# A decoder layer's last stage: spilled rows laid out by tile, more gathers in the U phase, and the final normalisation reordered

## The chip, the cores and the metric

One core of one Trainium2 chip. The metric is device time in microseconds (us) of one execution. A core has TensorE (PE in the profile; PEld is its weight load), VectorE (DVE), ScalarE (ACT), GpSimd (POOL) and SyncE (SP), and 16 DMA engines that all queues share. All data are float32; 128 partitions.

## The reference, cut to what matters

A post-norm layer on 256 tokens of width 2048: mixed attention, cross-attention, then a retrieval layer over 16384 experts. The change touches the last part:

```python
u = exp_u[eidx]; v = exp_v[eidx]                      # 8 heads x 16 experts for each token
a = gelu(einsum('td,thkd->thk', xb, u))
return einsum('thk,thkd->td', gw * a, v)
...
h = layernorm(DN_ALPHA * h + peer(h), ln3_g, ln3_b)   # mean, variance over 2048
```

## The kernel before

**Stages.** Until about 690 us the core does attention and the expert choice. Then comes the U phase: the expert table U passes through as 128 chunks ("units") of 1 MB, each 128 experts. `unit(k)` multiplies it on TensorE with the 144 "dense" tokens (`h2T`, NU = 144); ScalarE applies gelu to the result (`gelu(k)`), which frees its PSUM bank for unit k + 2. The V phase follows: 128 chunks of V, 1 MB each. Every chunk is split on ScalarE into a rounded high part (`split_high`) and on VectorE into the rest (`split_low`), the weights of the chunk likewise (`w_high`, `w_low`), and TensorE multiplies in three passes for the first 128 tokens (`whole_products`, L1065 to L1068, three matmuls for each 512 columns) and two for the next 64 (`rest_products`, L1055 and L1057). Tokens 0 to 191 so pass through the stream of V.

**The gathered tokens.** The other 64 tokens (ND = 192 to 255) are not in the dense product. Their experts are fetched row by row: one "gather" is an indirect DMA of 128 rows of 8 KB (1 MB) into `rows` (3 buffers), issued by GpSimd, and one VectorE instruction over 128x2048. There are 176: 48 of U (`FIRST`) for tokens 144 to 191, which get their U part in this way, 64 of U and 64 of V for the last 64 tokens. VectorE multiplies a gather of U with `hrow`, the tokens' own rows, and sums it (L1825); a gather of V is added into `hrow` (L1831). `hrow` must hold the right tokens for each group: `class_rows(0)` loads 32 rows four times (gathers 0 to 31), `class_rows(1)` 16 rows eight times (gathers 32 to 47), L675 64 rows twice (from gather 48 on). They come from `h_rows`, a copy of the residual that was written to DRAM and has the shape (128, 2, 2048): the two tiles' rows alternate. GpSimd may issue such a load only when the gathers before it are used (`row_used`), and VectorE waits for it (`hrow_landed`) before it uses the next one.

**Quads.** In the first part of the U phase the choice of experts of the dense tokens is turned into gate matrices, four tokens at a time: VectorE makes `one_hots(n)` (L1936, L1939; three buffers), TensorE multiplies them (`quad(n)`, L1022), ScalarE copies the result (L1377, L1378), VectorE multiplies the gates of units already done (`quad_gates`, L1948; `chunk_gates`, L1955). 36 quads lie between the units 27 to 53, one for each 12 of a unit's 16 steps; 12 more later, from unit 94 (`FINISH_AT`). `ga` holds three units' gelu results until `chunk_gates` has used them.

**Order by hand.** VectorE's order is written out. In quad n it does `one_hots(n)`, `quad_gates(n - 1)`, `chunk_gates`, and then as many gathers as `in_quads(n)` says. `IN_CHOICE, IN_QUADS, IN_U = 4, 28, 76` are the numbers of gathers done by the end of the choice, of the 36 quads, and of the U phase; between them they are spread evenly over quads or units (`in_units`), and the other 100 over the V chunks (`in_chunks`). `WGELU_AT` is the V chunk at which ScalarE applies gelu to the gathered sums, which must lie behind gather 112. The queue of SyncE loads the stream: U into 6 slots once the early ones are used up, a slot being refilled when its unit is done (`u_done`); V chunk 0 takes the slot of unit 122.

**The end.** The last three chunks (125 to 127, `ENDING`) are ordered otherwise. TensorE waits until all three are split, then does `rest_products` of all, then `folded(j)`: with a 0/1 matrix it adds `hrow`'s two halves for the gathered tokens and `accC` (ScalarE's copy of the rest sum, L1430) into one bank (L1087, L1088), and then `whole_products`. VectorE adds the residual (`hend`, re-read from DRAM) with `bn_stats`, first for tile 1 (`add_folded`), then tile 0 (`add_whole`), and each tile is normalised in two passes of four instructions (`centred` L1737, `scaled` L1746), ScalarE giving the square root. SyncE stores each quarter of a tile as it is ready.

Of the kernel before, what the change touches and what calls it, by code (L numbers as in the profile page):

```python
# [21 lines left out]
P = 128  # L22
# [81 lines left out]
RH = 3  # L104
# [18 lines left out]
WGELU_AT = 44  # L123


IN_CHOICE, IN_QUADS, IN_U = 4, 28, 76
# [98 lines left out]
def build(nc, a):  # L225
    with ExitStack() as ctx:
# [137 lines left out]
        fold = sb("fold", [P, NS + P])  # L364
# [148 lines left out]
        back_ready = sem("back_ready")  # L513
        stored = sem("stored")

        hdram = nc.dram_tensor("h2_rows", (P, TT, D), F32, kind="Internal").ap()
# [5 lines left out]
        def _(sp):  # L522
# [46 lines left out]
            for n, t in enumerate((1, 0)):  # L569
# [8 lines left out]
        def _(pool):  # L578
# [49 lines left out]
            pool.dma_start(hdram, hres[:]).then_inc(spilled, 16)  # L628
# [42 lines left out]
            for n in range(FIRST, FIRST + 2 * GATHERS):  # L671
                pool.wait_ge(row_used, n - BUFS + 1)
                if n == FIRST + BUFS - 1:
                    for half in range(2):
                        pool.dma_start(hrow[half * NS:(half + 1) * NS, :], hdram[NS:P, 1, :]).then_inc(hrow_landed, 16)  # L675
# [10 lines left out]
        def _(pe):  # L686
# [396 lines left out]
            def folded(j):  # L1083

                pe.wait_ge(c_out, j + 1)
                cols = slice(j * 512, (j + 1) * 512)
                pe.matmul(bank[C_BANK + j][:, :], fold[:, NS:NS + P], hrow[:, cols], start=True, stop=False)  # L1087
                pe.matmul(bank[C_BANK + j][:, :], fold[:, 0:P], accC[:, cols], start=False, stop=True).then_inc(back_ready, 1)  # L1088

            for c in range(ENDING, CHUNKS):  # L1090
# [9 lines left out]
            for j in range(NQ):  # L1100
                for c in range(ENDING, CHUNKS):
                    last = whole_products(c, j, False, c == CHUNKS - 1)
                last.then_inc(v_bank, 1)
# [3 lines left out]
        def _(act):  # L1107
# [298 lines left out]
            for k in range(QUADS_S, CHUNKS):  # L1406
# [10 lines left out]
                if k == CHUNKS - 2:  # L1417
# [13 lines left out]
            deviation(4, slice(1, 2))  # L1431
            deviation(5, slice(0, 1))
# [3 lines left out]
        def _(dve):  # L1436
# [203 lines left out]

            def add_folded(j):

                h = hend[:, 1, j * 512:(j + 1) * 512]
                dve.wait_ge(back_ready, j + 1)
                dve.scalar_tensor_tensor(out=h, in0=h, scalar=ALPHA, in1=bank[C_BANK + j][:, :], op0=ALU.mult,
                                         op1=ALU.add).then_inc(dve_nb, 1)
                dve.wait_ge(dve_nb, 16 + j + 1)
                st.done(dve.bn_stats(stats[:, 1, j, :], h))
# [268 lines left out]
            st.done(dve.memset(fold[:, NS:P], 0.0))  # L1917
            for c in (0, P):
                st.done(dve.tensor_tensor(fold[:, c:c + NS], ident[:, 0:NS], ident[:, NS:P], ALU.add))
# [213 lines left out]
```

## Time and profile before

| | |
|---|---|
| median of 3 runs | 1806.81 us (1802.96 to 1808.49) |
| the profiled execution | 1805.1 us, span 1803.4 us |
| busy share | PE 97%, PEld 84%, DVE 72%, ACT 36%, POOL 23% |
| granted TensorE clock | 0.994 of full over the span |
| DMA | 579.68 MB, mean 321 GB/s |

The span is from the first to the last instruction; 1.7 us lie around it. "Busy" counts overlapping instructions once. In the rows "x" is a number of instructions, and a name in brackets after a time is what ended the idle time before an instruction.

### The profile page before, as it was taken

The numbers are of one execution on the slowest core, as the hardware profiler recorded it, in microseconds if no ns is written. First come the engines' busy times: TensorE is split into PE (matmuls) and PEld (weight loads), VectorE is DVE, ScalarE is ACT, GpSimd is POOL, SyncE is SP. The second block draws the span as 40 slices with busy tenths as digits, with TensorE's granted clock in tenths as the row PEclk, the third lists the DMA queues.
The fourth block names the chain that finished last, engine by engine and source line by source line (L and its number), as shares of the span: only waits on it lengthen the run. The fifth ranks groups of instructions, "written<-read, shape, count | busy, mean of one in ns | idle before, by whom it ended". The sixth has DMA issues, their size and how long they took to land.

```text
span 1803.4 us, 25422 instructions
## 1 busy us (share of the span) xinstructions
PE 1750.6 (97%) x10428; PEld 1521.4 (84%) x10428; DVE 1295.1 (72%) x1823; ACT 647.4 (36%) x1033; POOL 409.4 (23%) x290
## 2 busy tenths in 40 slices
PE   7999999999999999999998999999999999999995
PEld 6888888888788999999998899977777777777773
DVE  6544555568584399899344474479999899999996
ACT  5434555444534101212000020044545554455441
POOL 1000123000000012111221211123334455555530
PEclk9999999999999999999999999999999999999998
DMA  9654433756335697999999999999999999999992
GB/s 353 244 177 176 150 139 119 297 192 227 128 142 228 229 367 281 375 386 389 358 388 421 383 420 418 421 355 412 421 422 421 421 421 421 420 420 415 421 375 103
DMA packets 81091, 579.68 MB, mean 321 GB/s; under 512 B 9568, under 2 KB 9632, under 8 KB 11728
## 3 DMA queue, kind: packets, MB, share of 16 engines
q1 hardware_dynamic: 52848, 374.37, 52.9%
q0 software_dynamic: 28128, 203.69, 28.0%
q8 instruction: 83, 1.36, 0.3%
q14 instruction: 32, 0.26, 0.0%
HBM read 573.73 MB, written 4.19 MB: 320 GB/s over the span
## 4 chain that ended last, share of the span: by engine, by line
PE 87%; DMA 7%; DVE 3%; ACT 1%; issue 1%; POOL 0%; SPq 0%; DVEq 0%; ACTq 0%
PE bank L1007 22%; PE bank L704 11%; PE bank L721 10%; PE bank L1055 6%; PE bank L1057 6%; PE bank L1065 6%; PE bank L1068 6%; PE bank L1066 6%; PE bank L706 6%; DMA slots<-in_stream 5%; PE bank L1022 2%; DMA hrow<-h_rows 1%; DMA rows<-in_peer_v,eidx 1%; PE bank L944 1%; DMA act_raw<-in_xT 1%
## 5 line engine op out<-in xcount | busy, mean ns | idle before, releaser
L1007 PE MATMUL bank<-h2T,slots 128*128 128x144 f32 x3744 | 470.7, 287 | 12.4 <-DMA slots<-in_stream 10.2
L1007 PEld LDWEIGHTS bank<-h2T,slots 128*128 128x128 f32 x3744 | 462.4, 190 | 14.9 <-ACT ga L1352 9.9
L704 PE MATMUL bank<-act_split,ring_hi 128*128 128x512 f32 x896 | 318.1, 399 | 10.3 <-DVE ring_lo L1456 10.0
L1445 DVE TENSOR_TENSOR ring_lo<-ring_raw,ring_hi 128x2048 fp32r<-128x2048 f32 x90 | 205.9, 2291 | 137.8 <-ACT ring_hi L1122 137.5
L1825 DVE SCALAR_TENSOR_TENSOR rows<-rows,hrow 128x2048 f32<-128x2048 f32 x112 | 256.0, 2285 | 56.3 <-DMA hrow<-h_rows 28.8
L706 PE MATMUL bank<-act_split,ring_lo 128*128 128x256 f32 x896 | 251.2, 280 | 0.0
L677 POOL DMA_INDIRECT rows<-in_peer_v,eidx x64 | 190.1, 2970 | 166.8 <-DVE hrow L1831 146.5
L704 PEld LDWEIGHTS bank<-act_split,ring_hi 128*128 128x128 f32 x896 | 169.0, 189 | 50.4 <-DVE act_split L1456 9.6
L1122 ACT CAST ring_hi<-ring_raw 128x2048 fp32r<-128x2048 f32 x90 | 171.9, 1910 | 92.9 <-PE bank L721 73.6
L677 POOL DMA_INDIRECT rows<-in_peer_u,eidx x64 | 104.5, 1633 | 295.2 <-DVE rows L1825 294.3
L706 PEld LDWEIGHTS bank<-act_split,ring_lo 128*128 128x128 f32 x896 | 170.0, 190 | 0.1
L721 PE MATMUL bank<-ring_hi,act_split 128*128 128x512 f32 x512 | 160.7, 393 | 0.0
L1831 DVE SCALAR_TENSOR_TENSOR hrow<-rows,wpair,hrow 128x2048 f32<-128x2048 f32 x63 | 148.0, 2349 | 11.9 <-DMA rows<-in_peer_v,eidx 10.9
L1068 PE MATMUL bank<-low_slots,w_split 128*128 128x512 f32 x384 | 151.0, 393 | 0.0
L1057 PE MATMUL bank<-low_slots,w_split 128*64 128x512 f32 x384 | 150.2, 391 | 0.0
L1352 ACT ACTIVATE ga<-bank 128x144 f32<-128x144 f32 (+13 forms) x101 | 27.7, 275 | 314.6 <-PE bank L1007 302.1
L721 PEld LDWEIGHTS bank<-ring_hi,act_split 128*128 128x128 f32 x512 | 96.9, 189 | 20.1
L668 POOL DMA_INDIRECT rows<-in_peer_u,eidx_b x48 | 49.4, 1030 | 225.0 <-DVE rows L1825 218.5
L721 PE MATMUL bank<-ring_lo,act_split 128*128 128x512 f32 x256 | 100.2, 391 | 0.0
L609 POOL TENSOR_SCALAR z<-z,rr 128x128 f32<-128x128 f32 (+1 forms) x48 | 35.9, 763 | 260.7 <-DVE rr L1575 256.7
L1397 ACT CAST high_a<-slots 128x2048 fp32r<-128x2048 f32 x33 | 62.9, 1907 | 70.9 <-PE bank L1057 49.8
L1955 DVE TENSOR_TENSOR w_back<-ga,w_back 128x144 f32<-128x144 f32 x64 | 19.4, 307 | 94.8 <-ACT ga L1352 94.8
(295 smaller groups left out, 2881.1 us busy)
## 6 DMA issues: line engine op xcount, KB each, us to landing
slots<-in_stream SPq DMA_DIRECT2D x213, 1024.0 KB, 12.8
ring_raw<-in_stream SPq DMA_DIRECT2D x91, 1024.0 KB, 4.8
grown<-in_stream SPq DMA_DIRECT2D x32, 1024.0 KB, 12.8
front_slots<-in_stream SPq DMA_DIRECT2D x7, 1024.0 KB, 15.7
w<-in_w SPq DMA_DIRECT2D x4, 1024.0 KB, 8.8
spill_slots<-in_stream SPq DMA_DIRECT2D x4, 1024.0 KB, 14.8
gb<-in_ln_g POOLq DMA_DIRECT2D x3, 1024.0 KB, 9.8
gb<-in_ln_b POOLq DMA_DIRECT2D x3, 1024.0 KB, 11.7
```

The costliest lines, as they stand in the source:

```text
L677: pool.indirect_dma_start(rows[:, n % BUFS, :], None, table, bass.IndirectOffsetOnAxis(ap=eidx[:, k:k + 1], axis=0)).then_inc(row_landed[n ...
L704: pe.matmul(bank[n % 2][:, :], hi[:, k * P:(k + 1) * P], act_split[:, k].rearrange("p c t -> p (c t)"), start=(k == 0), stop=False, skip_g ...
L706: last = pe.matmul(bank[n % 2][:, 0:T], lo[:, k * P:(k + 1) * P], actT_hi[:, k, :], start=False, stop=(k == KO - 1), skip_group_check=True)
L721: last = pe.matmul(outs[t][:, :], act[x][:, k, t * P:(t + 1) * P], ring[w][:, r, j * 512:(j + 1) * 512], start=(q == 0 and j == 0 and n == 0),
L1007: last = pe.matmul(bank[(N_U + k) % 2][:, 0:NU], u_slot(k)[:, ko * P:(ko + 1) * P], h2T[:, ko, :], start=(ko == 0), stop=(ko == KO - 1))
L1055: pe.matmul(rest[:, :], w_split[:, c % RW, W_PAIR:W_PAIR + P], hi[:, cols], start=first, stop=False, skip_group_check=True)
L1057: return pe.matmul(rest[0:NS, :], w_split[:, c % RW, P:ND], lo[:, cols], start=False, stop=final, skip_group_check=True)
L1068: return pe.matmul(whole[:, :], w_split[:, c % RW, 0:P], lo[:, cols], start=False, stop=final, skip_group_check=True)
L1122: act.copy(ring_hi[:, r, :], ring_raw[:, r, :]).then_inc(hi_ready, 1)
L1445: dve.tensor_tensor(ring_lo[:, r, :], ring_raw[:, r, :], ring_hi[:, r, :].bitcast(F32), ALU.subtract).then_inc(lo_ready, 1)
L1825: ins = dve.scalar_tensor_tensor(out=rows[:, b, :], in0=rows[:, b, :], scalar=1.0, in1=hrow[:], op0=ALU.mult, op1=ALU.mult, accum_out=to)
L1831: ins = dve.scalar_tensor_tensor(out=hrow[:], in0=rows[:, b, :], scalar=wpair[:, k:k + 1], in1=hrow[:], op0=ALU.mult, op1=ALU.add)
```

## The change

- `h_rows` gets the shape (2, 128, 2048): each tile's rows are contiguous in DRAM. The write and all reads follow.
- `IN_QUADS` 28 becomes 36 and `IN_U` 76 becomes 82; `WGELU_AT` 44 becomes 39. 94 gathers are left for the V phase.
- `split_high(0)` is put one unit sooner in ScalarE's order, `split_low(0)` ahead of the last unit's gates and gather in VectorE's.
- The end: chunks 125 and 126 are multiplied before chunk 127 is waited for; the fold matmul is 64 rows of `accC` alone and comes last; the gathered halves are added by a DMA within SBUF (`shifted`) and one VectorE instruction; tile 0 is finished before tile 1; mean and variance come from sums written beside the residual additions (`accum_out`) and from eight ScalarE squares instead of `bn_stats`; the normalisation writes its first pass into `rows`.

```diff
-WGELU_AT = 44
-IN_CHOICE, IN_QUADS, IN_U = 4, 28, 76
+WGELU_AT = 39
+IN_CHOICE, IN_QUADS, IN_U = 4, 36, 82
...
-        hdram = nc.dram_tensor("h2_rows", (P, TT, D), F32, kind="Internal").ap()
+        hdram = nc.dram_tensor("h2_rows", (TT, P, D), F32, kind="Internal").ap()
...
-                    pool.dma_start(hrow[e * n:(e + 1) * n, :], hdram[at:at + n, 1, :]).then_inc(hrow_landed, 16)
+                    pool.dma_start(hrow[e * n:(e + 1) * n, :], hdram[1, at:at + n, :]).then_inc(hrow_landed, 16)
...
+            pool.wait_ge(row_used, FIRST + 2 * GATHERS)
+            pool.dma_start(rows[NS:P, 0, :], hrow[0:NS, :]).then_inc(shifted, 16)
             pool.wait_ge(raw_slot(CHUNKS - 1)[1], 16 * raw_slot(CHUNKS - 1)[2])
-            pool.dma_start(hend[:], hdram).then_inc(hend_landed, 16)
+            pool.dma_start(hend[:], hdram.rearrange("t p d -> p t d")).then_inc(hend_landed, 16)
...
+            last = CHUNKS - 1
+            for c in range(ENDING, last):
+                pe.wait_ge(w_ready, c + 1)
+                pe.wait_ge(split_lo, c + 1)
+                for j in range(NQ):
+                    rest_products(c, j, False, False)
+            for j in range(2):
+                for c in range(ENDING, last):
+                    whole_products(c, j, False, False)
+            pe.wait_ge(w_ready, CHUNKS)
+            pe.wait_ge(split_lo, CHUNKS)
+            for j in range(2):
+                whole_products(last, j, False, True).then_inc(v_bank, 1)
             for j in range(NQ):
+                rest_products(last, j, False, True).then_inc(rest_done, 1)
+            for j in range(2, NQ):
                 for c in range(ENDING, CHUNKS):
-                    last = rest_products(c, j, False, c == CHUNKS - 1)
-                last.then_inc(rest_done, 1)
-            pe.wait_ge(row_used, FIRST + 2 * GATHERS)
+                    ins = whole_products(c, j, False, c == last)
+                ins.then_inc(v_bank, 1)
             for j in range(NQ):
-                folded(j)
...
+                pe.wait_ge(c_out, j + 1)
+                pe.matmul(bank[C_BANK + j][0:NS, :], fold[:], accC[:, j * 512:(j + 1) * 512], start=True,
+                          stop=True).then_inc(back_ready, 1)
...
-                if k == CHUNKS - 2:
+                if k == CHUNKS - 3:
                     split_high(0)
...
-            deviation(4, slice(1, 2))
-            deviation(5, slice(0, 1))
+            for n, t in enumerate((0, 1)):
+                act.wait_ge(mean_ready, n + 1)
+                for j in range(NQ):
+                    act.activation(rows[:, 0, j * 512:(j + 1) * 512], hend[:, t, j * 512:(j + 1) * 512], ACT.Square,
+                                   bias=minus_mean[:, t:t + 1], accum_out=square_sum[:, t, j:j + 1]).then_inc(squares_done, 1)
+                deviation(4 + n, slice(t, t + 1))
...
-            split_low(0)
+                if k == CHUNKS - 2:
+                    split_low(0)
...
+                if m == CHUNKS - RH - 2:
+                    dve.wait_ge(shifted, 16)
+                    dve.tensor_tensor(hrow[NS:P, :], hrow[NS:P, :], rows[NS:P, 0, :], ALU.add).then_inc(gathered_in, 1)
...
+            add_gathered()
             for j in range(NQ):
-                add_folded(j)
-            half_variance(1)
-            for j in range(2):
                 add_whole(j)
-            last_norm(1, 4)
-            for j in range(2, NQ):
-                add_whole(j)
-            half_variance(0)
-            last_norm(0, 5)
+            mean(0)
+            dve.wait_ge(gb_landed, 96)
+            st.settle()
+            for j in range(NQ - 1):
+                add_rest(j)
+                last_centred(0, j)
+            add_rest(NQ - 1)
+            mean(1)
+            last_centred(0, NQ - 1)
+            variance(0, 0)
+            st.settle()
+            for j in range(NQ):
+                last_scaled(0, 0, j)
+            for j in range(NQ):
+                last_centred(1, j)
+            variance(1, 1)
+            st.settle()
+            for j in range(NQ):
+                last_scaled(1, 1, j)
```

`add_gathered` is one addition over 64 partitions x 2048, `add_whole` and `add_rest` one each for 512 columns; `mean` is three small instructions, `variance` three.

## Rows read from the trace of the kernel before

**Rows 1.** The page: busy time, share of the span, instructions.
```profile
PE 1750.6 (97%) x10428; PEld 1521.4 (84%) x10428; DVE 1295.1 (72%) x1823; ACT 647.4 (36%) x1033; POOL 409.4 (23%) x290
```
**Rows 2.** Windows: stretch, us, busy (x instructions) by engine, PEclk, DMA share, GB/s.
```profile
11.00:13.00 2.00, 1.88 (x8) 1.32 (x7) 1.65 (x2) 0.71 (x2) 0.00 (x0) 1.00 1.01 417
740.00:860.00 120.00, 120.00 (x1004) 120.00 (x1003) 109.44 (x252) 24.27 (x110) 19.66 (x21) 1.00 0.99 392
894.00:908.00 14.00, 14.00 (x116) 14.00 (x116) 0.00 (x0) 0.87 (x3) 1.95 (x3) 1.00 1.02 234
900.00:1020.00 120.00, 107.58 (x855) 105.12 (x854) 50.44 (x67) 7.60 (x27) 23.17 (x20) 1.00 1.01 391
1020.00:1162.00 142.00, 142.00 (x1171) 142.00 (x1170) 76.73 (x139) 17.63 (x58) 21.57 (x23) 1.00 1.01 420
```
**Rows 3.** Waits of the whole span: who, for what, us in total, times, longest.
```profile
DVE rows L1825 <- DMA hrow<-h_rows: 28.8, 2, 17.6
PE bank L1007 <- DMA slots<-in_stream: 10.2, 10, 2.5
```
**Rows 4.** Timeline of VectorE: quad 32, and the wait at gather 32.
```profile
845.46 1.34 DVE L1936 TENSOR_SCALAR oh<-iota_row,idxT 128x128 f32<-128x128 f32 x4
847.11 0.35 DVE L1948 TENSOR_TENSOR w_front<-bank,w_front 128x200 f32<-128x200 f32 x1
847.58 2.28 DVE L1825 SCALAR_TENSOR_TENSOR rows<-rows,hrow 128x2048 f32<-128x2048 f32 x1
910.10 2.29 DVE L1825 SCALAR_TENSOR_TENSOR rows<-rows,hrow 128x2048 f32<-128x2048 f32 x1 [17.65 <-DMA hrow<-h_rows]
```
**Rows 5.** Timeline of TensorE: the matmuls of quads 31 and 33.
```profile
845.01 1.05 PE L1022 MATMUL bank<-oh 128*128 128x128 f32 x8
...
852.68 1.05 PE L1022 MATMUL bank<-oh 128*128 128x128 f32 x8
```
**Rows 6.** Timeline of GpSimd: the load of 16 rows eight times.
```profile
891.03 3.92 POOL L636 DMA_DIRECT2D hrow<-h_rows  x8 [6.93 <-DVE rows L1825]
```
**Rows 7.** DMA issues, median us to landing: 800:840 (two), 915:960, 1190:1230, whole span (last).
```profile
slots<-in_stream SPq DMA_DIRECT2D x8, 1024.0 KB, 9.1
rows<-in_peer_u,eidx_b POOLq DMA_INDIRECT x8, 10.1
...
slots<-in_stream SPq DMA_DIRECT2D x10, 1024.0 KB, 24.0
...
rows<-in_peer_u,eidx POOLq DMA_INDIRECT x6, 12.9
...
hrow<-h_rows POOLq DMA_DIRECT2D x8, 128.0 KB, 11.4
```
**Rows 8.** Timeline: first V chunk.
```profile
1180.22 1.90 ACT L1397 CAST high_a<-slots 128x2048 fp32r<-128x2048 f32 x1 [2.67 <-DMA slots<-in_stream]
...
1184.60 0.47 PE L1065 MATMUL bank<-high_a,w_split 128*128 128x512 f32 x1 [3.45 <-DVE low_slots L1971]
```
**Rows 9.** Timeline of the end: chunk 127, first fold, last products, last VectorE pair.
```profile
1764.21 2.29 DVE L1971 TENSOR_TENSOR low_grown<-grown,high_b 128x2048 fp32r<-128x2048 f32 x1 [2.10 <-ACT high_b L1397]
1766.65 0.77 PE L1055 MATMUL bank<-high_c,w_split 128*128 128x512 f32 x1 [4.46 <-DVE low_grown L1971]
1773.77 1.02 PE L1087 MATMUL bank<-hrow,fold 128*128 128x512 f32 x2
1780.23 0.79 PE L1065 MATMUL bank<-high_c,w_split 128*128 128x512 f32 x1
1788.74 0.40 PE L1068 MATMUL bank<-low_grown,w_split 128*128 128x512 f32 x1
1798.91 1.41 DVE L1746 SCALAR_TENSOR_TENSOR hend<-hend,rstd,gb 128x512 f32<-128x512 f32 x2
```
**Rows 10.** Groups on ScalarE: copy of 512 columns, and reading an accumulator.
```profile
L1208 ACT ACTIVATION_READ_ACCUMULATOR z<-z,nm 128x1 f32 x48 | 9.1, 190 | 0.0
L1430 ACT COPY accC<-bank 128x512 f32<-128x512 f32 x4 | 2.3, 586 | 8.0 <-PE bank L1057 8.0
```

More of the change, by code:

```diff
@@ L567, in _ @@
                 sp.dma_start(tile, a["stream"][S_V0 + c]).then_inc(landing, 16)
-            for n, t in enumerate((1, 0)):
+            for n, t in enumerate((0, 1)):
                 for j in range(NQ):
@@ L674, in _ @@
                     for half in range(2):
-                        pool.dma_start(hrow[half * NS:(half + 1) * NS, :], hdram[NS:P, 1, :]).then_inc(hrow_landed, 16)
+                        pool.dma_start(hrow[half * NS:(half + 1) * NS, :], hdram[1, NS:P, :]).then_inc(hrow_landed, 16)
                 table, k = (a["peer_u"], n - FIRST) if n < FIRST + GATHERS else (a["peer_v"], n - FIRST - GATHERS)
@@ L1639, in norm @@
                         spare.pop(0)()
[L1641 to L1648, printed above, removed]
             def residual_low(kq, hi_first):
@@ L1914, in _ @@
                 dve.tensor_tensor(pick[:, t, 2], pick[:, t, 2], spread(gsum[:, t]), ALU.mult).then_inc(pick_ready, 1)
-            st.done(dve.memset(fold[:, NS:P], 0.0))
-            for c in (0, P):
-                st.done(dve.tensor_tensor(fold[:, c:c + NS], ident[:, 0:NS], ident[:, NS:P], ALU.add))
+            st.done(dve.memset(row_sum[:], 0.0))
+            st.done(dve.tensor_tensor(fold[:], ident[:, 0:NS], ident[:, NS:P], ALU.add))
             dve.wait_ge(spilled, 16)
@@ L2015, in _, with add_gathered @@
                 gathers(in_chunks(m))
-            def last_norm(t, turn):
-                dve.wait_ge(gb_landed, 96)
-                marks = [centred(t, j, gb3, hend) for j in range(2)]
-                for j in range(NQ):
-                    scaled(t, j, gb3, marks[j], turn, hend)
-                    if j + 2 < NQ:
-                        marks.append(centred(t, j + 2, gb3, hend))
+                if m == CHUNKS - RH - 2:
+                    dve.wait_ge(shifted, 16)
+                    dve.tensor_tensor(hrow[NS:P, :], hrow[NS:P, :], rows[NS:P, 0, :], ALU.add).then_inc(gathered_in, 1)
+            def add_gathered():
+                h = hend[NS:P, 1, :]
+                dve.wait_ge(hend_landed, 16)
+                dve.wait_ge(gathered_in, 1)
+                st.done(dve.scalar_tensor_tensor(out=h, in0=h, scalar=ALPHA, in1=hrow[NS:P, :], op0=ALU.mult, op1=ALU.add,
+                                                 accum_out=row_sum[NS:P, 1, 0:1]))
             def add_whole(j):
@@ new lines, in add_rest, with mean @@
+            def add_rest(j):
+                dve.wait_ge(back_ready, j + 1)
+                h = hend[0:NS, 1, j * 512:(j + 1) * 512]
+                st.done(dve.scalar_tensor_tensor(out=h, in0=h, scalar=ALPHA, in1=bank[C_BANK + j][0:NS, :], op0=ALU.mult,
+                                                 op1=ALU.add, accum_out=row_sum[0:NS, 1, j:j + 1]))
+            def mean(t):
+                st.settle()
+                st.done(dve.tensor_reduce(mv2[:, t, 1:2], row_sum[:, t, :], AX_X, ALU.add))
+                st.settle()
+                st.done(dve.tensor_scalar(mv2[:, t, 0:1], mv2[:, t, 1:2], 1.0 / D, None, ALU.mult))
+                dve.tensor_scalar(minus_mean[:, t:t + 1], mv2[:, t, 1:2], -1.0 / D, None, ALU.mult).then_inc(mean_ready, 1)
@@ new lines, in variance, with last_centred @@
+            def variance(n, t):
+                dve.wait_ge(squares_done, NQ * (n + 1))
+                st.done(dve.tensor_reduce(rstd[:, t:t + 1], square_sum[:, t, :], AX_X, ALU.add))
+                st.settle()
+                st.done(dve.tensor_scalar(rstd[:, t:t + 1], rstd[:, t:t + 1], 1.0 / D, EPS, ALU.mult, ALU.add))
+                st.settle()
+                dve.reciprocal(rstd[:, t:t + 1], rstd[:, t:t + 1]).then_inc(var_ready, 1)
+            def last_centred(t, j):
+                cols = slice(j * 512, (j + 1) * 512)
+                st.done(dve.scalar_tensor_tensor(out=rows[:, 1 + t, cols], in0=hend[:, t, cols], scalar=mv2[:, t, 0:1],
+                                                 in1=gb3[:, 0, cols], op0=ALU.subtract, op1=ALU.mult))
@@ L2036, in _, with last_scaled @@
+            def last_scaled(n, t, j):
+                cols = slice(j * 512, (j + 1) * 512)
+                dve.wait_ge(rstd_ready, 4 + n)
+                dve.scalar_tensor_tensor(out=hend[:, t, cols], in0=rows[:, 1 + t, cols], scalar=rstd[:, t:t + 1],
+                                         in1=gb3[:, 1, cols], op0=ALU.mult, op1=ALU.add).then_inc(ln_ready, 1)
+            add_gathered()
             for j in range(NQ):
-                add_folded(j)
-            half_variance(1)
-            for j in range(2):
```

33 lines of the change are left out of this document (16 added, 17 removed).

## The prediction

> **What bounds the kernel now.** I read the page first: TensorE is busy for 97% of the span [rows 1], so a microsecond counts only where TensorE waits, or after its last product. Next came the windows, to find those places. Between 740 and 860 us TensorE has no gap, VectorE is busy 109.4 of 120 us, and the DMA engines move 392 GB/s at share 0.99. Later stretches run at 420, so a little room for transfers is left there. From 900 to 1020 TensorE executes 855 matmuls where the pace of the next stretch (1171 in 142 us, 8.25 per us) gives 990. The 135 missing ones are 16.4 us of real idleness [rows 2]. This is the largest loss of the second half. From about 1190 to 1762 TensorE is without gaps, so the V phase is a fixed length to which nothing in this change adds matmuls.
>
> The waits say where the 16.4 us come from. VectorE waits twice, 28.8 us in all, for `hrow<-h_rows`, and TensorE waits ten times for slots of the stream [rows 3]. The timeline shows the first of these: GpSimd is released at 890.9, issues eight loads in 3.9 us, and VectorE goes on at 910.1, 19.2 us after the release [rows 4, 6]. Meanwhile all transfers together move only 234 GB/s at a full share [rows 2]. The gathers held up then come in a burst, and the stream's landing goes from 9.1 us to 24.0 us [rows 7], more than six slots cover. So TensorE's loss is mostly late slots after a slow load of `hrow`.
>
> Two other places matter. V chunk 0 lands at 1180.2 and TensorE starts on it at 1184.6 after 3.45 us of idleness [rows 8]. And at the end TensorE idles 4.46 us for chunk 127; after its last product at 1789.1, VectorE still works until 1800.3, and the last store ends the span at 1803.4 [rows 9].
>
> **Part 1: the end.** Chunk 126 is split before 1762.2, where TensorE now stops. After the change it goes on: 16 rest products and 12 whole products of chunks 125 and 126. The 36 whole products of the end start over 8.51 us, 0.24 apart with the first ones slower [rows 9]; I take 0.235. So these 28 last 6.6 us, to 1768.8. Chunk 127's low part is ready at 1766.5 now. The new addition over 64x2048 on VectorE is priced like the gather's 2.28 us [rows 4], of which 2.10 us fit in the idleness ahead of that split [rows 9]: ready at 1766.8, hidden by the 28 products. If that cover were gone it would cost 2.3 us. Its DMA within SBUF is issued at about 1752, some 10 us before its use. On GpSimd's queue it stands ahead of `hend` and the last gains, whose landing it delays by perhaps 3 us; both are needed only after 1766.8 and about 1777, so nothing is late.
>
> Then 6 + 8 + 18 products at 0.235 bring TensorE to 1776.3, and the folds follow. The eight fold matmuls of before took 1780.23 - 1773.77 = 6.5 us, 0.81 each [rows 9]; the four that are left are 3.3 us, and the end is 1779.6 instead of 1789.1. VectorE becomes the bound. An instruction over 512 columns starts 0.66 us after the one before it (1.41 us for two less 0.75, [rows 9]). Its last `add_whole` is at 1777.1, `mean` about 0.55: 1777.7. Three pairs of rest and first pass, the fourth rest, `mean`, the fourth first pass and `variance` are 8 x 0.66 + 0.55 + 0.65 = 6.5: 1784.2. ScalarE's four squares cost 4 x (0.59 + 0.19) = 3.1 us [rows 10] from 1777.8 and are done by 1781, under VectorE's work; a table load on either side fits as well. After the root (0.3) come 4 + 4 instructions (5.3), during which the squares of tile 1 are hidden, then `variance` and root (1.0), and four more (2.7): 1793.5. Before it was 1800.3. The gain is 6.8 us; I take 7.0 with the saved waits between `bn_stats` and its addition. Bounds: 5 if accumulators cost VectorE 0.1 us each and the squares of tile 1 are late; 8 if the additions from PSUM are as cheap as 0.62. TensorE's new slack there (it ends 14 us before the end) costs nothing.
>
> **Part 2: eight more gathers in the 36 quads.** TensorE's pitch is (852.68 - 845.01) / 2 = 3.84 us a quad [rows 5]. VectorE's work without a gather is 847.58 - 845.46 = 2.1 us, a gather 2.2 to 2.3 [rows 4]. At 8 gathers in 9 quads that is 4.1 us a quad late in the stage, and some 3.9 over the whole: VectorE becomes the bound by a little. For the DMA, 0.75 + 0.89 transfers a quad at 2.5 us (1.05 MB at 420 GB/s) are 4.1 us, also over 3.84. Over 33 quads that is 8 us, less what the buffers hold at the start, about two transfers (5 us). I take 3 us. The bounds are 0 (all absorbed) and 15: a gather's landing of 12.9 us [rows 7] and its use of 2.3 are a round of 15.2 for three buffers, 5.07 apiece; 29 gathers are 147 us against 126.5, less 5.
>
> **Part 3: the slow load moves into the quads.** This is what the numbers 28 and 36 decide. Now gather 32 comes at unit 61, where only `chunk_gates` stands behind it, and three `ga` buffers cover most of the wait. With 36, `in_quads(31)` is 32 and `in_quads(32)` is 33: VectorE meets `hrow_landed` in quad 32, and behind it in its order stand `one_hots(33)` and the gates. TensorE can do quad 32 and its 12 steps and then stops. On the present timeline gather 31 is used at 845.5, the load is released there, and TensorE would start quad 33 at 852.7 [rows 5]. With L from release to landing, quad 33 starts at 845.5 + L + 2.2 (gather 32) + 1.7 (one-hots), that is, L - 3.3 us late. L was 19.2 at 894 under a full stream. In the quads the stream is lighter, and it stops when TensorE does; 3.9 us of issue and a median landing of 11.4 [rows 6, 7] give 15.3. I take 16: 12.7 us, and 1 us for quads 34 and 35, where VectorE's 4.3 us again exceeds 3.84. 13.7 in all; bounds 8 (L = 10.4, if the load goes at full rate) and 17 (L = 19.2).
>
> **Part 4: what the wait gives back.** While TensorE stands, the stream fills all slots, and the later stage starts with landings near 9 us instead of in arrears. It has 46 gathers instead of 48 over 74 units. The second slow load (64 rows twice) moves from unit 86 to 74; with one first-time delay of 10 us and 0.1 us more for each unit, landings come to about 21 us, near the edge. So of the 16.4 us I leave 3, bounds 0 and 10: the term is -13.4.
>
> **Part 5: V chunk 0.** Putting its split sooner does nothing by itself, since the split waits for the landing [rows 8]. With fewer arrears at the end of U it lands sooner: I take -1.5, bounds -3.2 and 0. `WGELU_AT` follows the gather count (112 is reached at chunk 38 instead of 43) and is costed at nothing; V is TensorE's, with six gathers fewer beside it.
>
> **Part 6: the layout.** Does it make the slow load fast? The rows speak against it: at 11 to 13 us the transfers are quarters of `xT`, 4 KB from every 16 KB, the same pitch, and move 417 GB/s [rows 2]. What sets the slow loads apart is their target of 16 or 64 partitions. I cost the layout at nothing. The Trainium skill, "SBUF — State Buffer", section on the DMA port swizzle, says that partitions 0 to 63 reach only half of the 16 ports and measured 196 GB/s there; the slow stretch at 234 GB/s agrees, and by that rule L stays as it is. Its page "DMA: Bandwidth & Descriptors", under latency and other measured facts, advises to lay tiles out contiguously where row pitches are large powers of two; if that held at 16 KB, it would be the faster rival below.
>
> **Sum.** -7.0 + 3 + 13.7 - 13.4 - 1.5 = -5.2 us against the profiled 1805.1. The median of the runs lies 1.7 above that execution; so 1806.8 - 5.2 = 1801.6.
>
> **Rivals.** (a) The layout does cure the load: L falls to about 10.4 and Part 3 to 8, the second load loses nothing and Part 4 leaves 1 of 16.4: -13 us, 1793.8. For it: the load is slow and the source pitch is what is odd about `h_rows`; against it: the row at 11 us. (b) Slower: gathers limit the quads. If the round of three buffers is over 15 us, Part 2 is 13.6 or more and the total passes +5.4; at 15.2 us it is 15.5: +7.3, 1814. For it: landings of 12.9 [rows 7]; against it: 10.1 in the quads now, and the lag lightens the stream itself. (c) The later stage stays in arrears: with Part 4 leaving 10 instead of 3 the total is +1.8, 1808.6: the wait in the quads is simply added. For it: the 24.0 us landings after one slow load.
>
> **How the numbers follow.** Chances: my forecast 0.5, (a) 0.15, (b) 0.15, (c) 0.2. The forecast's own range is 1795 to 1807. A measurement of this kernel can tell about 0.3%, 5.4 us, from no change. Faster than that: (a) wholly, and a little under half of the forecast with its centre on the edge and the gain at the end the surest term: 0.40. Slower: (b) and a part of (c): 0.21. Within: 0.39. The range that leaves 2 in 10 out goes from 1791 to 1812.
>
> **What would show it.** Right: a wait of VectorE for `hrow` of about 14 us near 850 with `one_hots(33)` behind it; TensorE idle 11 to 14 us there for L1936 and L1939, and few missing matmuls afterwards; the V phase of unchanged length; TensorE's last product some 14 us before the end. Wrong: a load of `hrow` that moves over 350 GB/s; gather waits of VectorE between 740 and 845; slot waits again in the later stage; squares on the path of the end.

## The result and the profile after

The kernel after takes 1815.01 us (median of 6 runs, 1811.93 to 1816.22), the kernel before beside it 1806.31 (6 runs): ratio 1.0047, 95% interval 1.0034 to 1.0059. It is slower, and the forecast of 1801.6 was 13 us too low; the time lies above the range of 1791 to 1812. The profiled execution has a span of 1812.3 us, 8.9 more than before's 1803.4.

First the windows of the kernel after (stretch, us, busy by engine, clock, DMA share, GB/s). The last one runs from ScalarE's gelu of unit 54 to that of unit 127, nearly all units behind the quads; under it stands the same stretch of before, and two rows of ScalarE's timeline show where such a stretch begins and ends.

```profile
740.00:860.00 120.00, 113.14 (x918) 110.51 (x917) 112.96 (x246) 22.35 (x100) 24.29 (x27) 1.00 1.00 408
860.00:900.00 40.00, 24.18 (x178) 23.99 (x178) 17.68 (x36) 3.54 (x16) 7.93 (x12) 0.79 0.87 291
859.20:876.60 17.40, 5.59 (x47) 5.37 (x45) 1.83 (x7) 0.83 (x4) 4.95 (x9) 0.78 1.00 285
899.00:1203.40 304.40, 299.21 (x2437) 297.72 (x2436) 146.65 (x231) 32.23 (x105) 43.56 (x47) 1.00 1.01 406
```
```profile
868.30:1182.00 313.70, 300.42 (x2436) 297.75 (x2434) 149.27 (x235) 31.96 (x105) 56.21 (x58) 1.00 1.01 403
```
```profile
898.99 0.29 ACT L1364 ACTIVATE ga<-bank 128x144 f32<-128x144 f32 x1 [3.63 <-PE bank L1017]
...
1203.41 0.29 ACT L1364 ACTIVATE ga<-bank 128x144 f32<-128x144 f32 x1 [3.63 <-PE bank L1017]
```

TensorE had no gap from 740 to 860 before [rows 2]; now it has. The waits of after say for whom (who, for what, us in total, times, longest; TensorE's from 840 on, VectorE's from 700 on).

```profile
PE bank L1032 <- DVE oh L1942: 15.8, 1, 15.8
PE bank L1017 <- DMA slots<-in_stream: 5.2, 8, 0.8
```
```profile
DVE rows L1832 <- DMA hrow<-h_rows: 27.3, 2, 15.6
DVE rows L1832 <- DMA rows<-in_peer_u,eidx: 10.2, 4, 4.2
DVE rows L1832 <- DMA rows<-in_peer_u,eidx_b: 7.0, 13, 0.9
```

The wait for `hrow`, and late slots, were there before [rows 3]; new is that TensorE stands behind one-hots, once, for 15.8 us. The timeline of after shows the place (start, us, engine, line, operation, count, idle time before it). GpSimd issues `class_rows(1)`, VectorE makes the one-hots of quad 33 (L1942) only after gather 32 (L1832), and TensorE waits for them:

```profile
727.85 1.05 PE L1032 MATMUL bank<-oh 128*128 128x128 f32 x8
...
860.79 1.05 PE L1032 MATMUL bank<-oh 128*128 128x128 f32 x8
880.61 2.04 PE L1032 MATMUL bank<-oh 128*128 128x128 f32 x8 [15.82 <-DVE oh L1942]
887.20 1.05 PE L1032 MATMUL bank<-oh 128*128 128x128 f32 x8
```
```profile
859.19 3.96 POOL L644 DMA_DIRECT2D hrow<-h_rows  x8 [3.40 <-DVE rows L1832]
```
```profile
876.57 2.29 DVE L1832 SCALAR_TENSOR_TENSOR rows<-rows,hrow 128x2048 f32<-128x2048 f32 x1 [15.57 <-DMA hrow<-h_rows]
...
878.79 1.12 DVE L1942 TENSOR_SCALAR oh<-iota_row,idxT 128x128 f32<-128x128 f32 x4
```

Quad 32 comes at 860.8; in before it came at 848.8, one pitch after 845.0 [rows 5]. Quad 33 follows 19.8 us later instead of 3.84, and its matmuls take 2.04 us instead of 1.05: the mean granted clock is 0.78 in the stall's window, between the levels of 1.2 and 2.4 GHz. The start of V and the end answer to [rows 8, 9]:

```profile
1197.33 1.90 ACT L1409 CAST high_a<-slots 128x2048 fp32r<-128x2048 f32 x1 [1.47 <-DMA slots<-in_stream]
1199.26 2.29 DVE L1977 TENSOR_TENSOR low_slots<-slots,high_a 128x2048 fp32r<-128x2048 f32 x1 [0.85 <-ACT high_a L1409]
1203.12 0.49 PE L1075 MATMUL bank<-high_a,w_split 128*128 128x512 f32 x1
```
```profile
1778.36 2.29 DVE L2025 TENSOR_TENSOR hrow<-hrow,rows 64x2048 f32<-64x2048 f32 x1
1780.96 2.28 DVE L1977 TENSOR_TENSOR low_grown<-grown,high_b 128x2048 fp32r<-128x2048 f32 x1
1792.46 3.65 PE L1114 MATMUL bank<-accC,fold 128*64 128x512 f32 x8
1806.32 2.74 DVE L2076 SCALAR_TENSOR_TENSOR hend<-rows,rstd,gb 128x512 f32<-128x512 f32 x4 [0.34 <-ACT rstd L1139]
```

V chunk 0 is split well ahead of TensorE's use, and TensorE passes from U to V without a gap. From the low part of chunk 127 to the end of the span it was 39.2 us [rows 9] and is 31.3 (1812.3 - 1780.96).

**The 8.9 us, stage by stage.** Quad 0 starts 1.7 us later (726.18 in before's timeline, 727.85 here). Quads 0 to 32 take 132.9 us instead of 122.7: +10.3. Quad 33 is a further 16.0 late and quad 34, after the slow clock, 2.7 more: +18.7. Unit 54 to unit 127: 313.7 to 304.4, -9.3. From there to V's first matmul: 2.6 to -0.3, -2.9. The V phase: -2.0. The end: -7.9 from the low part of chunk 127 on, and +0.3 ahead of it, since the addition L2025 held that low part back: -7.6. Together +8.9.

### The profile page after: what moved, and what is told of

It reads as the page before. It is cut to its first block, busy times and chain, and to the rows that moved or that the text cites. A ratio compares the mean times of both kernels' runs of the same rounds, so it can differ in the third digit from the quotient of the medians.

```text
span 1812.3 us, 25425 instructions
## 1 busy us (share of the span) xinstructions
PE 1750.8 (97%) x10420; PEld 1522.3 (84%) x10420; DVE 1293.4 (71%) x1831; ACT 653.2 (36%) x1049; POOL 419.9 (23%) x291
## 4 chain that ended last, share of the span: by engine, by line
PE 85%; DMA 8%; DVE 5%; issue 2%; ACT 0%; POOL 0%; SPq 0%; DVEq 0%; ACTq 0%
PE bank L1017 20%; PE bank L714 11%; PE bank L731 10%; PE bank L1078 7%; PE bank L1076 7%; PE bank L1075 6%; PE bank L1067 6%; PE bank L1065 6%; PE bank L716 6%; DMA rows<-in_peer_u,eidx_b 4%; DMA slots<-in_stream 3%; DVE rows L1832 1%; PE bank L1032 1%; DMA hrow<-h_rows 1%; PE bank L954 1%
## 5 line engine op out<-in xcount | busy, mean ns | idle before, releaser
L1832 DVE SCALAR_TENSOR_TENSOR rows<-rows,hrow 128x2048 f32<-128x2048 f32 x112 | 256.0, 2285 | 45.2 <-DMA hrow<-h_rows 27.3
L685 POOL DMA_INDIRECT rows<-in_peer_u,eidx x64 | 112.8, 1763 | 299.7 <-DVE rows L1832 299.4
```

What stands on the lines that cost most here:

```text
L685: pool.indirect_dma_start(rows[:, n % BUFS, :], None, table, bass.IndirectOffsetOnAxis(ap=eidx[:, k:k + 1], axis=0)).then_inc(row_landed[n ...
L1832: ins = dve.scalar_tensor_tensor(out=rows[:, b, :], in0=rows[:, b, :], scalar=1.0, in1=hrow[:], op0=ALU.mult, op1=ALU.mult, accum_out=to)
```

## The experiments

Each was timed beside the kernel before; the ratio is to before in the same job. "Stretch" is from unit 54 to unit 127 in the profiled execution.

| run | us | ratio [95%] | stretch | V starts |
|---|---|---|---|---|
| numbers only | 1823.6 | 1.0100 [1.0085, 1.0116] | 303.1 | 1203.2 |
| end only | 1799.6 | 0.9957 [0.9943, 0.9971] | 314.5 | 1187.7 |
| 32 in quads, 82 | 1799.8 | 0.9960 [0.9946, 0.9973] | 317.2 | 1189.6 |
| 28 in quads, 82 | 1812.0 | 1.0031 [1.0018, 1.0044] | 329.1 | 1199.7 |
| 36, 76 | 1809.3 | 1.0019 [1.0008, 1.0030] | 299.2 | 1197.8 |
| 32, 76 | 1792.5 | 0.9912 [0.9897, 0.9928] | 310.9 | 1180.8 |
| wide load (36, 82) | 1802.4 | 0.9971 [0.9956, 0.9985] | 301.1 | 1192.4 |
| narrow from copy (36, 82) | 1813.2 | 1.0042 [1.0025, 1.0058] | 303.8 | 1202.5 |
| wide in pieces (36, 82) | 1803.8 | 0.9984 [0.9972, 0.9997] | 300.4 | 1189.4 |
| layout only | 1805.8 | 1.0000 [0.9989, 1.0011] | 314.3 | 1185.8 |
| half rows in quads (36, 82) | 1804.1 | 0.9984 [0.9974, 0.9994] | 303.2 | 1194.8 |
| half rows in 20 of U (28, 82) | 1793.4 | 0.9918 [0.9891, 0.9945] | 310.8 | 1182.0 |
| half rows in all 54 of U (28, 82) | 1778.3 | 0.9848 [0.9823, 0.9874] | 298.4 | 1168.0 |
| wide, 32, 76 | 1781.8 | 0.9871 [0.9854, 0.9887] | 300.1 | 1168.7 |
| wide, 32, 73 | 1781.1 | 0.9862 [0.9846, 0.9878] | 297.4 | 1166.9 |

**The two halves of the change.** The constants alone in the kernel before:

```diff
-WGELU_AT = 44
-IN_CHOICE, IN_QUADS, IN_U = 4, 28, 76
+WGELU_AT = 39
+IN_CHOICE, IN_QUADS, IN_U = 4, 36, 82
```

> The kernel before with the three constants alone (36 gathers by the end of the 36 quads, 82 by the end of the U phase, the wide gelu at unit 39); old layout, old end. Theory A, that the whole loss is made by the number 36, in the quads, and the new end gains its 7 to 8 us: V starts some 18.5 us later than before (about 1203), with a VectorE wait for the second class load of about 15.6 us at about 861, and the kernel takes 16 to 18 us longer than before. Rival B, that the layout or the new end makes part of the loss: V still starts 18 us late only if the layout has no part in it; with a part, the wait for the load is shorter than 15.6 us or the quads lose less than 10 us, and the kernel is under 12 us slower than before.

And the new end alone, all else as before:

> The kernel before with the reordered end alone (ScalarE's squares, order of the last products, the fold by a transfer); numbers 28, 76 and 44, the old layout and the place of the first V split stay as before. Theory A: 7 to 8 us faster than before, all of it between the last chunk's landing and the last store, the start of V within 1 us of before's 1184.6. Rival B, that the new end gains less than its rows say because its extra transfer or squares cost elsewhere: less than 4 us, with the V phase longer than before's.

The numbers alone cost 18.3 us, and V starts at 1203.2 as in after; VectorE waits 15.3 us for `hrow` at 876.7. Theory A holds there, at the upper edge of its size. The end alone gains 5.7 us by the medians and 7.8 by the ratio. In its trace the low part of chunk 127 lies 31.3 us before the end of the span, as in after and against 39.2 in before, which is theory A's gain. But V starts 3.1 us later than in before, where within 1 us was expected: 2.4 of them are there at quad 0 already (728.6), and the stretch took 0.7 more. The layout alone:

```diff
-        hdram = nc.dram_tensor("h2_rows", (P, TT, D), F32, kind="Internal").ap()
+        hdram = nc.dram_tensor("h2_rows", (TT, P, D), F32, kind="Internal").ap()
```

> The kernel before with the layout of the spilled rows alone (tile by tile), all else as before. Theory A, that the layout is worth nothing: within 2 us of before, the two waits for hrow together at 28 to 30 us as before's 28.8, and the throughput in 894 to 908 as low as before's. Rival C, that neighbouring rows read faster than rows 16 KB apart: waits together under 24 us and 3 to 6 us faster than before.

No difference. Its wait and its window read as before's [rows 2, 3]:

```profile
DVE rows L1825 <- DMA hrow<-h_rows: 29.8, 2, 18.1
```
```profile
894.00:908.00 14.00, 14.00 (x116) 14.00 (x116) 0.00 (x0) 0.87 (x3) 2.56 (x5) 1.00 1.04 229
```

**How many gathers in the quads.** In the kernel after, with 82 kept:

```diff
-IN_CHOICE, IN_QUADS, IN_U = 4, 36, 82
+IN_CHOICE, IN_QUADS, IN_U = 4, 32, 82      # and 4, 28, 82
```

> The kernel after with 32 gathers by the end of the quads in place of 36; 82 by the end of the U phase stays. Gather 32, the first that needs the second class load, then falls behind the quads as in the kernel before, and the quads carry 28 gathers (0.78 a quad) in place of 32. Theory A, that density and the load each cost their part: VectorE's own work for a quad falls from 3.93 to about 3.7 us, under TensorE's 3.84, so the quads lose 0 to 3 us in place of 10.3, and the load's wait moves from between quads to the start of the next units, where the slots' depth hides part of it as before; 10 to 20 us faster than after, at or under the time of before. Rival B, that the gathers' landing limits the quads at this density too: the 7 us of waits for gathers in the quads stay, and the kernel gains only what the moved load gives, 5 to 8 us against after. Rival C, that the 15 us of the load cost the same wherever they stand: gain of no more than 7 us against after.

> The kernel after with before's 28 gathers by the end of the quads, and 82 (not 76) by the end of the U phase. Theory A: the quads run as in before (quad 32 at 848 to 850), V starts at before's 1184.6 or up to 3 us later for the six gathers more in the U units, and the end gains its 7 us: 4 to 8 us faster than before, 13 to 17 us faster than after. Rival B, that the six gathers more in the U units cost VectorE's time there as they did in the quads: V starts over 5 us later than in before, and the kernel is within 3 us of before.

With 32, quad 32 comes 123.7 us after quad 0 (before 122.7, after 132.9): all but 1.0 us of the loss in the quads is gone, as theory A has it. With 28 theory A was wrong: 1812.0, 6.7 us slower than before although the quads run as before's, which is more than rival B allowed too. Its stretch of units is 15 us longer than before's, at the same throughput, and TensorE waits there for slots of the stream (second fence: us in total, times, longest), where before waited 10.2 us [rows 3]:

```profile
868.20:1197.30 329.10, 306.68 (x2436) 303.01 (x2434) 160.15 (x245) 31.87 (x105) 57.22 (x63) 0.98 1.01 403
```
```profile
PE bank L1017 <- DMA slots<-in_stream: 18.0, 17, 4.1
```

403 GB/s in 329.1 us are 132.6 MB; before moved 126.4 in 313.7. Six gathers are 6.3 MB. So these units wait for bytes, and the number 82, which I had costed at nothing by itself, has a price. Hence the next two:

```diff
-IN_CHOICE, IN_QUADS, IN_U = 4, 36, 82
+IN_CHOICE, IN_QUADS, IN_U = 4, 36, 76      # and 4, 32, 76; WGELU_AT = 44
```

> The kernel after with 76 gathers by the end of the U phase in place of 82 (the wide gelu back at unit 44), 36 by the end of the quads as in after. Theory E, formed from the four runs before: the U units behind the quads run at TensorE's pace of 3.92 us a unit only where the transfers, which are at 421 GB/s, keep up, so each gather of 1.05 MB that must land there costs up to 2.5 us, while V chunks run at TensorE's pace of 4.60 us and have room for it: V starts 6 to 14 us sooner than after's 1203, V takes 0 to 4 us longer, and the kernel is 6 to 12 us faster than after. Rival F, that the six gathers cost the same in either phase: V starts sooner by as much as V then takes longer, and the kernel is within 3 us of after.

> The kernel after with 32 gathers by the end of the quads and 76 by the end of the U phase: 44 gathers in the U units, where before has 48, and the run with 32 and 82 has 50. Theory E: the six gathers fewer than with 32 and 82 save up to 15 us in the U units, bounded by TensorE's pace there, and V takes up to 4 us more: 7 to 13 us faster than with 32 and 82, about 1787 to 1793, under both kernels. Rival F: within 3 us of 1799.8, the time with 32 and 82.

Rival F falls in both: the stretch is 5.2 and 6.3 us shorter, and V takes 1.7 and 0.7 us more. Theory E has the direction, its sizes only just or not quite: 5.7 us against after (6 to 12 expected), V starting 5.3 us sooner (6 to 14), and 7.3 against 32 and 82 (7 to 13); these are medians of different jobs, and the ratios give 5 and 9. With 36 and 76 the stretch is 299.2 us, and TensorE is busy for 297.9 of them, so there was no more to gain. With 32 there was room, and the six gathers still gave only 1.05 us each, where the four from 54 to 50 (28 to 32 in the quads, both with 82) gave 11.9 us together and the six of 28 and 82 over the end alone cost 14.6. So a gather in these units costs 1 to 3 us, the more the more of them there are; one price of 2.5 us does not fit all runs.

**Bytes or VectorE.** Half rows for the gathers of one stage leave VectorE's work alone. In the quads of after:

```diff
-                pool.indirect_dma_start(rows[:, n % BUFS, :], None, a["peer_u"],
+                short = BUFS <= n < SETS[0]
+                pool.indirect_dma_start(rows[:, n % BUFS, 0:D // 2 if short else D], None,
+                                        a["peer_u"].rearrange("e (h c) -> (e h) c", h=2) if short else a["peer_u"],
```

> The kernel after (36, 82), but the gathers 3 to 31 fetch 1024 columns a row in place of 2048, from a view of the table in half rows, so these dot products are not the reference's; VectorE's instructions and their shapes stay as they are. Theory A, that 7 us of the 10.3 lost in the quads are waits for gathers to land and some 3 us are VectorE's own work of 3.93 us a quad against TensorE's 3.84: the waits of VectorE for gathers in 740 to 860 fall from 7.0 to under 1 us, quad 32 comes 5 to 8 us sooner than after's 860.8, at 853 to 856. Rival D, that VectorE's own work is the whole limit and the waits only fill slack of it: quad 32 comes less than 3 us sooner.

Quad 0 is at the same 727.85 as in after, quad 32 at 852.6, 8.2 us sooner, just over theory A's 8, and VectorE's waits for gathers ahead of it are gone. Rival D falls. What is left over before's 122.7 us is 2.1 us, VectorE's own work. The stall at the load stays:

```profile
852.59 1.05 PE L1034 MATMUL bank<-oh 128*128 128x128 f32 x8
873.40 2.05 PE L1034 MATMUL bank<-oh 128*128 128x128 f32 x8 [16.80 <-DVE oh L1944]
```

Behind the quads, with 28 and 82:

> The run with 28 and 82 gathers, but the gathers 28 to 81, those of the U units behind the quads, fetch 1024 columns a row in place of 2048 from a view of the table in half rows, so these dot products are not the reference's; VectorE's instructions stay. It moves 54 times 0.52 MB less, 28 MB. Theory E, that the six gathers cost 12.4 us there as bytes: the stretch from unit 54 to unit 127 falls from 329.1 us to 298 to 306 (297.4 is the shortest any run had), V starts at 1168 to 1176, and the kernel is 23 to 30 us faster than its 1812.0. Rival J, that VectorE's 2.4 us for each gather or the order of its queue makes the loss: the stretch stays above 318 us.

The edit did not do what its expectation says: the gathers from 48 on have an issue line of their own, so only 28 to 47 were halved, 10.5 MB less instead of 28. The stretch fell by 18.3 us to 310.8, under rival J's 318 and over theory E's 306, the kernel by 18.6. Two waits of TensorE for VectorE were left (4.0 and 2.2 us), so rival J was not out. So both lines were edited:

> As the run before it, which halved only the gathers 28 to 47 (those of the second group have an issue line of their own): here all 54 gathers of the U units behind the quads, 28 to 81, fetch half rows, so these dot products are not the reference's; VectorE's instructions stay. Theory E: the stretch from unit 54 to unit 127, 329.1 us with whole rows and 310.8 with 20 of them halved, falls to 298 to 304, and the kernel takes 1778 to 1788 us. Rival J, that what was left of it with 20 halved is VectorE's work or the order of its queue: the stretch stays at 308 us or more and the kernel at 1790 or more.

```profile
869.90:1168.30 298.40, 297.62 (x2437) 297.39 (x2437) 164.19 (x248) 31.98 (x106) 61.22 (x64) 1.00 0.95 354
```

The stretch is 298.4 us with all of VectorE's work in it, TensorE has no gap but 0.8 us, and the DMA share has fallen to 0.95. So with whole rows the units are bound by bytes, and rival J falls. The two slow loads of `hrow` stand in this stretch too (VectorE waits 16.8 and 12.6 us for them): with fewer bytes beside them they cost TensorE next to nothing.

**Why the load of `hrow` is slow.** A DRAM copy `hwide` holds the 16, 32 or 64 rows repeated to 128; each load then is one transfer over all partitions:

```diff
+            for c, (n, at) in enumerate(((CLASSES[0], first_token(0)), (CLASSES[1], first_token(1)), (NS, NS))):
+                for e in range(P // n):
+                    pool.dma_start(hwide[c, e * n:(e + 1) * n, :], hdram[1, at:at + n, :]).then_inc(wide_ready, 16)
...
-                for e in range(PIECES[c]):
-                    pool.dma_start(hrow[e * n:(e + 1) * n, :], hdram[1, at:at + n, :]).then_inc(hrow_landed, 16)
+                pool.dma_start(hrow[:], hwide[c]).then_inc(hrow_landed, 16)
```

> The kernel after (36, 82), but each load of hrow is one transfer of 128 rows out of a DRAM copy in which the 16, 32 or 64 rows stand 8, 4 or 2 times one after another (the copy is made once, early, by 14 transfers from DRAM to DRAM). Theory C, that the load is slow because each of its 8 transfers writes to 16 partitions only: from release to landing it takes about 10 us in place of 17.5, the wait in the quads falls from 15.6 to about 8, and the kernel is 6 to 9 us faster than after. Rival D, that it is slow because the queues already hold the slots' and gathers' bytes: the wait stays at 13 to 16 us and the kernel within 3 us of after.

The same source, narrow targets:

> The kernel after (36, 82) with its loads of hrow in the same 8, 4 or 2 transfers of 16, 32 or 64 partitions, but each reads its own rows of the DRAM copy of the wide-load run, where after reads the same 16 rows eight times. Theory C, that the narrow target (16 partitions a transfer) makes it slow: the wait in the quads stays at 14 to 17 us and the kernel within 2 us of after, some 10 us over the wide-load run. Rival G, that reading the same 128 KB of DRAM eight times at once makes it slow: the wait falls to about 10 us as in the wide-load run, and the time to within 3 us of its 1802.4.

And cut by columns, so that number and size of the transfers are after's and only the span of partitions is not:

```diff
-                pool.dma_start(hrow[:], hwide[c]).then_inc(hrow_landed, 16)
+                w = D // PIECES[c]
+                for e in range(PIECES[c]):
+                    pool.dma_start(hrow[:, e * w:(e + 1) * w], hwide[c, :, e * w:(e + 1) * w]).then_inc(hrow_landed, 16)
```

> The wide-load run (36, 82) with each load of hrow cut by columns into as many transfers as after has (4, 8 and 2, of 256, 128 and 512 KB), each over all 128 partitions, with pieces of 2, 1 and 4 KB a row. Theory C, that the span of partitions makes the load slow: the third load (2 transfers of 4 KB rows) moves at about 420 GB/s and is waited for some 8 to 9 us as in the wide-load run, and the second (8 of 1 KB rows) 9.6 to 12 us. Rival I, that the number and size of the transfers makes it slow: waits of about 12 and 15.9 us as in after, the throughput while they run near 300 GB/s, and the kernel at about 1813.

The window of the load in the quads, from GpSimd's first issue to VectorE's start, in the wide run, the narrow one from the copy, and the one in pieces:

```profile
858.90:870.30 11.40, 5.62 (x47) 5.40 (x45) 1.82 (x6) 0.83 (x4) 1.87 (x2) 0.87 1.00 411
```
```profile
859.00:876.70 17.70, 5.62 (x47) 5.40 (x45) 1.82 (x6) 0.83 (x4) 4.95 (x9) 0.78 1.01 287
```
```profile
854.90:866.90 12.00, 5.56 (x47) 5.34 (x45) 1.81 (x7) 0.83 (x4) 5.33 (x9) 0.83 1.00 384
```

After read 17.4 us at 285 GB/s. The source does not matter, the number of transfers little; the span of partitions is what does. Theory C was right in each of the three, not in all its sizes: the wide load's kernel is 12.6 us under after (6 to 9 expected) with a wait of 9.6 us in the quads (about 8), and in the run in pieces the third load was waited for 11.0 us (8 to 9). The Trainium skill, "SBUF — State Buffer", section "Can I just issue two DMAs to hit both halves?", says that only a single transfer over all 128 partitions reaches all 16 ports, and two transfers side by side on different partitions do not add up. These three rows agree in direction; they give the rate of all traffic together, not that of the load alone. For the third load (64 rows twice) only the throughput follows it: 318 GB/s over 13.2 us in after, 418 over 12.4 in two pieces, 421 over 9.7 as one transfer. Why two pieces take longer than one at the same throughput stays open.

**A version that beats both.** After with the wide loads, and 32 and 76, or 32 and 73:

> The kernel after with the numbers 32 and 76 and the wide loads of hrow, all that the runs so far speak for. Theory E, that the U units behind the quads are bound by transfers, at 421 GB/s where these run full and at 385 to 389 where the narrow loads of hrow stand: the wide loads lift those stretches to about 421, which over 124 MB is worth up to 10 us of the 311 from unit 54 to unit 127, less what TensorE's pace of 3.92 us a unit bounds; 4 to 9 us faster than the 1792.5 of 32 and 76 with narrow loads, about 1784 to 1789. Rival H, that the wide load matters only where it stands between quads: within 2 us of 1792.5.

> As the run before it, with 73 gathers by the end of the U phase (the wide gelu at unit 46). Theory E: the U phase may by now be at TensorE's pace, so three gathers fewer there save 0 to 5 us, while V's transfers come up against 421 GB/s (V moved 237 MB in 576 us, 411 GB/s, with 76) and take 2 to 8 us longer: within 4 us of the run with 76, rather slower. Rival: the U phase is still bound by transfers and V still has room, and it is 3 to 7 us faster.

1781.8 us with 76, 24 less than before and lower than theory E expected (1784 to 1789); rival H falls, and the stretch is 10.8 us shorter than with narrow loads. While the load runs, all traffic now keeps the rate that it has without one. The window 864 to 886 holds it with narrow loads (32 and 76) and with the wide one:

```profile
864.00:886.00 22.00, 22.00 (x181) 22.00 (x181) 1.88 (x7) 1.46 (x5) 4.92 (x9) 1.00 1.02 288
```
```profile
864.00:886.00 22.00, 22.00 (x182) 22.00 (x181) 6.96 (x11) 1.75 (x6) 2.87 (x3) 1.00 1.01 420
```

With 73 the stretch has no gap of TensorE at all (297.4 us, 2.7 less), and from its first matmul to the low part of chunk 127 V is 4.3 us longer: the same time within the runs' spread, as theory E has it.

## Why the prediction was wrong

In short: three terms of the sum carry the miss, two of them by a step that failed. Part 2 let waits for gathers and VectorE's own work hide behind each other and in the buffers, where they added up (+10.3 instead of +3). Part 4 left too little loss to the U units, since it did not count their bytes (-9.3 instead of -13.4). Part 3 had the right wait, too small (+18.7 instead of +13.7).

**Part 1, the end: right.** -7.0 forecast, -7.6 in the trace, and the end alone shows it. TensorE has no idleness for chunk 127 any more, the squares are off the path, and VectorE is the bound to the last store.

**Part 2, eight more gathers in the quads: the step that failed most.** I had +3, bounds 0 to 15, and it was +10.3. I set VectorE's work and the landing of gathers side by side and let the buffers absorb the start. But in the traces VectorE takes its instructions in the written order: a wait for a gather delays the next one-hots, and an engine that is busy for 112.96 of 120 us has little slack to win it back. The waits (7.0 us in 13) and the excess of its own work (2.1) come to 9.1 of the 10.3; the half rows took away 8.2 and left 2.1. The mechanism is near rival (b)'s (gathers limit the quads, 15.5 us), at two thirds of its price. The density decides: at 0.78 gathers a quad only 1.0 us is lost.

**Part 3, the slow load in the quads: right in mechanism, too small.** 13.7 forecast, 18.7 measured, above its upper bound of 17. The 5.0 us between them have three parts. L was 17.5 instead of 16 (1.5 us), since the load runs at 285 GB/s although TensorE stands; I had taken the 3.9 us of issue and a median landing for it. VectorE came late to gather 31 (1.6 us): the load was released 1.7 us before quad 32, not 3.3 us before it as on the old timeline, because Part 2's loss had used up that lead. And I had priced quads 34 and 35 at 1 us, where 2.7 came: after the stall the clock is down. How much of it is the load's own slowness the wide load shows: TensorE's wait is 9.85 us with it instead of 15.8.

**Part 4, what the wait gives back: too large, its reason only half of it.** -13.4 forecast, -9.3 measured. This is the second step that failed. TensorE's shortest stretch is 297.4 us; before lost 16.3 over it, which are the 16.4 of the forecast, and after 7.0, not 3. I put the loss down to late slots after a slow load and its burst. That holds in part: 32 and 76 carries 44 gathers in the stretch, two fewer than after, but has the slow load in it, and takes 310.9 us instead of 304.4; with the wide load it takes 300.1. Whether the slots that fill while TensorE stands, or the place of the load alone, makes this gain is not separated. What I left out is the balance of bytes: at 421 GB/s before's 126.4 MB need 300 us by themselves, the narrow loads keep the rate below that, and every further gather adds its 1 to 3 us. Of after's 7.0 us, six gathers fewer take away 5.2 (36 and 76), and wide loads 3.3 (36 and 82). I counted 46 instead of 48 gathers as a side matter and never asked what 40 would give. The 7.0 lie halfway between my 3 and rival (c)'s 10.

**Part 5: the size within its bounds, the reason half wrong.** -1.5 forecast, -2.9: V starts without a gap. I had written that the sooner split does nothing by itself. The numbers alone keep the old order; there chunk 0 has landed in time too, its low part stands behind VectorE's last gather, and V starts 1.3 us after the last gelu of U, against 2.6 in before and -0.3 in after. So about 1.3 us are the sooner landing and 1.6 the order.

**Part 6: right.** The layout is worth 0.0 +/- 2 us, and the target, not the source, makes the load slow. Rival (a) falls. The 234 GB/s that I held beside the Trainium skill's 196 are the rate of all traffic and not of the load, so they agreed in direction only. The rule beside rival (a) (the Trainium skill, "DMA: Bandwidth & Descriptors", latency and other measured facts: lay tiles out contiguously at row pitches of large powers of two) did nothing at 16 KB, in this case's own run.

**Not foreseen:** quad 0 came 1.7 us later, but among the runs it starts anywhere from 726.1 to 729.1 with no pattern; and six gathers fewer gave the V phase 2.0 us. The misses are +1.7, +7.3, +5.0, +4.1, -1.4, -2.0 and -0.6: 14.1 us, from -5.2 to 8.9.

## What to carry to other kernels

Price a transfer by the stage that carries it: here one gather costs 1 to 3 us among the U units, up to 0.3 in V (1.4 for the three that 73 puts there on top) and, up to 0.78 a quad, under 0.3 in the quads, above that 2.3. So moving gathers forward into a stage that waits for bytes was a loss. In the quads, where VectorE was busy for over 90% of the time and took its work in order, its waits and its work added up. And a load to few partitions slowed every transfer beside it: a wide load from a copy was worth 11 to 13 us by the medians (7 and 14 by the ratios) with 32 and 76, and with 36 and 82. The copy was made from 548 us on, where TensorE stays busy and the DMA share has room (over 540 to 575 us it is 0.77 in before and 0.93 with the copy).

## What the runs showed of the hardware

- Eight transfers to 16 partitions each hold all traffic to 285 GB/s at a DMA share of 1.00; the same bytes in eight transfers over 128 partitions let 384 pass, in one 411.
- Rows of 8 KB that lie 16 KB apart in DRAM are read no slower than neighbouring ones (234 GB/s against 229 in the window of the load, 1805.8 against 1805.8 us).
- After TensorE stood for 15.8 us, the next quad's matmuls took 2.04 us instead of 1.05. The granted clock of after was 0.50, the lower level of 1.2 GHz, from 873 to 880 while TensorE stood and still from 880.6 to 884 when it worked again, and 1.00 (2.4 GHz) from 887 on.
